# A rank for each chain, another order of weight tiles, and the last two doubling levels of a triangular inverse in array tiles

## The edit

Three things change. STREAM has another order of the same 28 tiles. RANK no longer gives one rank to all chains of a name: the n-th chain of a name has its own entry (conv3, fk2, unit1). And at levels 5 and 6 the products lt and tlt are computed only for the blocks that are filled: 8 products of 32x32 by 32 columns at level 5 and 4 of 64x64 by 64 columns at level 6, in place of 4 of 128x128 by 64 columns; VectorE copies or subtracts only those blocks, in two operations of 32 partitions at level 5 and in one of 64 partitions at level 6, and no longer multiplies by a mask.

```diff
@@ -61,8 +61,8 @@
 
 GKV = [("g" + "kv"[v], g) for g in range(GH) for v in range(2)]
 FKV = [("f" + "kv"[v], i) for i in range(FT) for v in range(2)]
-STREAM = [(tile[:-1], int(tile[-1])) for tile in """gk0 gv0 fk0 gk1 fq0 gq0 gv1 fv0 gq1 fq1 fq2 gq2 fq3 fk1 gk2 fv1 gv2 z0 z1 gk3 gv3 fk2 fv2 fk3 gq3 fv3 z2
-z3""".split()]
+STREAM = [(tile[:-1], int(tile[-1])) for tile in """gk0 gv0 fk0 gq1 fq0 gk1 gv1 fv0 gq0 fq2 fk1 fq1 fq3 gk2 gv2 fv1 gq2
+z0 z1 gk3 fk2 gv3 fv2 fk3 gq3 fv3 z2 z3""".split()]
 SPLIT = [m for m in STREAM if m in GKV or m in FKV]
 WSLOTS = 3
 
@@ -105,7 +105,8 @@
 
     out = [(("spread", g, h), 0, [("D", 1.4)])]
     for l in range(FIRST, LEVELS):
-        out += [(("lt", g, h, l), .85, [("D", .42)]), (("tlt", g, h, l), .85, [("D", .42)])]
+        pe, dv = (.5, .42) if l in (5,6,) else (.85, .42)
+        out += [(("lt", g, h, l), pe, [("D", dv)]), (("tlt", g, h, l), pe, [("D", dv)])]
         if l < LEVELS - 1:
             out.append((("tt", g, h, l), .44, [("A", .59)]))
         elif h == 1:
@@ -150,17 +151,19 @@
             "gate": ("rows",)}.get(step[0], step)
 
 
-RANK = {n: i for i, n in enumerate("""conv gdnout xa x split woutf fv scan negs z att out gates tail norm fk fq attout q mem ff load unit
-load_x main parts acc""".split())}
+RANK = {n: i for i, level in enumerate("""conv3 ; negs0 ; load_x0 conv1 conv5 ; unit2 ; fv0 ; parts0 ; fv2 ff0 ; out0 ; gdnout0 ; conv2 ; conv6 ; woutf0 ;
+conv7 ; conv4 fk3 scan0 ; fk0 ; tail0 ; load0 ; acc0 q0 att0 attout0 ; conv0 ; norm0 ; split0 ; unit3 ; fv1 ;
+fk1 fv3 ; xa0 unit0 unit1 ; z0 ; x0 ; gates0 fq0 fk2 mem0 ; main0""".split(";")) for n in level.split()}
 SLACK = 0.22
 
 
 def make_order():
 
-    streams = []
+    streams, count = [], {}
 
     def stream(name, steps, chained):
-        streams.append([RANK[name], list(steps), chained, 0])
+        count[name] = count.get(name, -1) + 1
+        streams.append([RANK[name + str(count[name])], list(steps), chained, 0])
 
     piece = 1.39
     main = []
@@ -932,12 +935,42 @@
             def lt(g, h, l):
                 if l == FIRST:
                     pe.wait_ge(sem["tm_spread"], nth("spread", g, h))
+                if l == 5:
+                    wait_free(pe, "lt", g, h, l)
+                    for c in range(4):
+                        for b in (1, 3):
+                            op = mm(bank("U%d" % h)[32 * b:32 * b + 32, 32 * c:32 * c + 32], ltT[g % 2][h][:, c, 32 * b:32 * b + 32],
+                                    tm[:, h, c, 32 * (b - 1):32 * b], start=True, stop=True)
+                    signal(op, "lt", g, h, l)
+                    return
+                if l == 6:
+                    wait_free(pe, "lt", g, h, l)
+                    for c in range(4):
+                        op = mm(bank("U%d" % h)[64:P, 64 * c:64 * c + 64], ltT[g % 2][h][0:64, c, 64:P], tm[0:64, h, c, 0:64],
+                                start=True, stop=True)
+                    signal(op, "lt", g, h, l)
+                    return
                 times4(("lt", g, h, l), bank("U%d" % h), lambda c: ltT[g % 2][h][:, c, :],
                        lambda c: tm[:, h, c, :].rearrange("p (n two s) -> p n two s", two=2, s=2 ** l)[:, :, 0, :], P // 2)
 
             def tlt(g, h, l):
                 if l == FIRST:
                     pe.wait_ge(sem["tmT_spread"], nth("spread", g, h))
+                if l == 5:
+                    wait_free(pe, "tlt", g, h, l)
+                    for c in range(4):
+                        for b in (1, 3):
+                            op = mm(bank("U%d" % h)[32 * b:32 * b + 32, 32 * c:32 * c + 32], tmT[:, h, c, 32 * b:32 * b + 32],
+                                    lt_t[:, h, c, 0:32], start=True, stop=True)
+                    signal(op, "tlt", g, h, l)
+                    return
+                if l == 6:
+                    wait_free(pe, "tlt", g, h, l)
+                    for c in range(4):
+                        op = mm(bank("U%d" % h)[64:P, 64 * c:64 * c + 64], tmT[64:P, h, c, 64:P], lt_t[64:P, h, c, :],
+                                start=True, stop=True)
+                    signal(op, "tlt", g, h, l)
+                    return
                 times4(("tlt", g, h, l), bank("U%d" % h), lambda c: tmT[:, h, c, :], lambda c: lt_t[:, h, c, :], P // 2)
 
             def tt(g, h, l):
@@ -1729,6 +1762,18 @@
                         ).then_inc(sem[done], 1)
 
             def lt(g, h, l):
+                if l == 5:
+                    dve.wait_ge(*full("lt", g, h, l))
+                    for b in (1, 3):
+                        p = slice(32 * b, 32 * b + 32)
+                        op = nc.vector.tensor_copy(lt_t[p, h, :, 0:32], four(bank("U%d" % h, P))[p])
+                    op.then_inc(out_of(("lt", g, h, l)), 1)
+                    return
+                if l == 6:
+                    dve.wait_ge(*full("lt", g, h, l))
+                    nc.vector.tensor_copy(lt_t[64:P, h, :, :], four(bank("U%d" % h, 2 * P))[64:P]
+                                          ).then_inc(out_of(("lt", g, h, l)), 1)
+                    return
                 c0 = C_LV + (l - 1) * (P // 2)
                 dve.wait_ge(*full("lt", g, h, l))
                 tt_(lt_t[:, h, :, :], four(bank("U%d" % h, 2 * P)), rep(cst[:, c0:c0 + P // 2], 4), ALU.mult
@@ -1736,6 +1781,17 @@
 
             def tlt(g, h, l):
                 dve.wait_ge(*full("tlt", g, h, l))
+                if l == 5:
+                    for b in (1, 3):
+                        p = slice(32 * b, 32 * b + 32)
+                        filled = tm[p, h, :, 32 * (b - 1):32 * b]
+                        op = tt_(filled, filled, four(bank("U%d" % h, P))[p], ALU.subtract)
+                    op.then_inc(out_of(("tlt", g, h, l)), 1)
+                    return
+                if l == 6:
+                    filled = tm[64:P, h, :, 0:64]
+                    tt_(filled, filled, four(bank("U%d" % h, 2 * P))[64:P], ALU.subtract).then_inc(out_of(("tlt", g, h, l)), 1)
+                    return
                 first = evens(tm[:, h, :, :], l)
                 tt_(first, first, four(bank("U%d" % h, 2 * P)).rearrange("p c (n s) -> p (c n) s", s=2 ** l), ALU.subtract
                     ).then_inc(out_of(("tlt", g, h, l)), 1)
```

## What the kernel has to compute

```
h  = rms_norm(x);  proj = h @ w_in          # FoX q|k|v, gates, GDN q|k|v, beta, decay, z
oA = forgetting_attention(fq, fk, fv, ...)  # 8 heads of 64
# gated delta rule, 4 heads of 128
gq, gk, gv = silu(causal_conv(...)), gq and gk with unit norm
L = where(strict, (k * beta) @ k.T * decay, 0)
T = inverse(I + L)                          # unit lower triangular
u = T @ v_beta;  w = T @ (k_beta * exp(gc))
scan over chunks: v_new = u - w @ state; o = ...; state = ...
x = x + concat(oA, oB) @ w_out
x = x + cross_attention(rms_norm(x), rms_norm(mem))
x = x + relu(rms_norm(x) @ w1)**2 @ w2
```

## Where the time went without the edit

| what | before |
|---|---|
| median of 3 runs | 647.41 us |
| profiled execution, its own time | 645.68 us |
| its span on the slowest core | 643.5 us (all cores 630.3 to 643.5) |
| TensorE matmuls (PE) | 560.5 us, 87% |
| TensorE weight loads (PEld) | 429.0 us, 67% |
| VectorE (DVE) | 380.9 us, 59% |
| ScalarE (ACT) | 252.4 us, 39% |
| GpSimd (POOL) | 27.4 us, 4% |
| chain that ended last | PE 77%, DVE 10%, DMA 6%, issue 3% |

### Profiler output for the unedited kernel

One profiled execution on the slowest core, in us unless ns is written; L12 is line 12 of the kernel. 1 busy time (PEld: TensorE's weight loads), 2 busy tenths in 40 slices (PEclk: granted clock), 3 DMA queues, 4 the chain that ended last, 5 costly groups with the idle time before them and its releaser, 6 DMA issues.

```text
span 643.5 us, 7367 instructions; the slowest of 8 cores (630.3 to 643.5 us)
## 1 busy us (share of the span) xinstructions
PE 560.5 (87%) x2782; PEld 429.0 (67%) x2790; DVE 380.9 (59%) x610; ACT 252.4 (39%) x467; POOL 27.4 (4%) x25
## 2 busy tenths in 40 slices
PE   2869985687999999799799999989896657999997
PEld 0538874466788987588577889865452243888885
DVE  5856889756655674657657645632212342688885
ACT  3246453523142141444432231332310342778873
POOL 3300007000000000000000000000000000000000
PEclk9979997988999999889799799989896968999999
DMA  7251120004010001201001000097304973599920
GB/s 226 94 173 66 34 98 25 9 33 165 0 34 2 2 33 35 65 34 66 2 33 34 34 33 2 8 324 289 131 0 154 326 304 114 208 327 327 361 101 33
DMA packets 9778, 69.72 MB, mean 108 GB/s; under 512 B 1136, under 2 KB 1392, under 8 KB 6800
## 3 DMA queue, kind: packets, MB, share of 16 engines
q1 hardware_dynamic: 9744, 69.26, 31.4%
HBM read 68.73 MB, written 0.52 MB: 108 GB/s over the span
## 4 chain that ended last, share of the span: by engine, by line
PE 77%; DVE 10%; DMA 6%; issue 3%; ACT 2%; POOL 1%; SPq 0%; DVEq 0%; ACTq 0%; POOLq 0%
PE ps L859 25%; PE ps L830 10%; PE ps L1148 7%; PE ps L1158 7%; PE ps L1063 5%; PE ps L824 4%; PE ps L1082 3%; PE ps L1050 3%; PE ps L1022 3%; DMA x_raw<-xt 2%; DMA block<-wblocks 2%; PE ps L1038 2%; PE ps L880 2%; PE ps L918 1%; PE ps L959 1%
## 5 line engine op out<-in xcount | busy, mean ns | idle before, releaser
L859 PE MATMUL ps<-x_hi,w_hi 128*128 128x512 f32 x256 | 109.1, 426 | 5.6 <-DVE w_lo L1643 4.7
L859 PE MATMUL ps<-x_hi,w_lo 128*128 128x512 f32 x256 | 102.9, 402 | 0.0
L859 PE MATMUL ps<-x_lo,w_hi 128*128 128x512 f32 x256 | 102.7, 401 | 0.0
L1919 DVE TENSOR_TENSOR part_lo<-block,part_hi 128x1024 fp32r<-128x1024 f32 x64 | 74.7, 1221 | 19.5 <-ACT part_hi L1452 19.5
L1452 ACT CAST part_hi<-block 128x1024 fp32r<-128x1024 f32 x64 | 62.9, 1045 | 7.0 <-PE ps L1148 3.7
L859 PEld LDWEIGHTS ps<-x_hi,w_hi 128*128 128x128 f32 x256 | 50.2, 196 | 15.9 <-DVE w_lo L1643 5.1
L859 PEld LDWEIGHTS ps<-x_hi,w_lo 128*128 128x128 f32 x256 | 49.7, 194 | 11.3
L859 PEld LDWEIGHTS ps<-x_lo,w_hi 128*128 128x128 f32 x256 | 50.0, 195 | 8.7 <-issue 0.2
L1063 PE MATMUL ps<-block,memT 128*128 128x512 f32 x64 | 32.2, 639 | 4.3 <-DMA block<-wblocks 2.3
L1369 ACT ACTIVATE probs<-ps,a_sc 128x1024 f32<-128x1024 f32 x8 | 8.9, 1116 | 51.2 <-DVE a_sc L1818 51.2
L1148 PE MATMUL ps<-part_hi,xg_hi 128*128 128x512 f32 x64 | 26.4, 413 | 2.4 <-DVE xg_lo L1880 2.4
(11 more groups left out here) (297 smaller groups left out, 1057.5 us busy)
## 6 DMA issues: line engine op xcount, KB each, us to landing
block<-wblocks SPq DMA_DIRECT2D x22, 2048.0 KB, 12.8
wraw<-wstream SPq DMA_DIRECT2D x28, 512.0 KB, 3.4
x_raw<-xt SPq DMA_DIRECT2D x8, 512.0 KB, 5.6
x_sq<-memtok SPq DMA_DIRECT2D x2, 512.0 KB, 5.1
memT<-memx SPq DMA_DIRECT2D x1, 1024.0 KB, 6.7
cst<-consts SPq DMA_DIRECT2D x1, 708.0 KB, 11.8
x_own<-x_mine SPq DMA_DIRECT2D x1, 512.0 KB, 18.9
out<-sq_t SPq DMA_DIRECT2D x2, 256.0 KB, 2.1
```

The costliest lines, as they stand in the source:

```text
L859: op = mm(bank(bank_of(last)), w[:, k, :], r[:, k, halves[h]], start=(k == 0 and a == 0), stop=(k == KT - 1 and a == 2))
L1919: tt_(part_lo[SLOT[B_FF + n // QUARTERS]][:, n % QUARTERS, :], raw_part(n), part_hi[:, n % HI_SLOTS, :].bitcast(F32), ALU.subtract).then_i ...
```

## Forecast, written ahead of the run

The prediction took TensorE to bound the stretch where the change acts. From 647 us it took 9 us for the array tiles and 5 us for the order, giving 633 us, with a range of 623 to 642 us.

## Measured

Change in run time: -9.4%.

The kernel after takes 585.89 us (median of 4 runs, 585.35 to 587.37), the kernel before 647.92 us beside it; the ratio is 0.9065, 95% interval 0.9031 to 0.9099. That is 62 us less (61 by the ratio), over four times the 14 us that were forecast.

The account below looks back on a forecast made before the run.

Parts of the forecast that it names:

- The bound by TensorE: 192 to 224 us: TensorE busy 31.80 of 32 us at clock 1.00, so a product's cost there comes off the time.
- The order's term: New tile order and a rank per chain: about a third of 14.6 us of TensorE waits filled, 5 us less.
- waits for vf and kf: TensorE's longest waits in the stretches with holes, for VectorE's conv and silu results: 8.7 and 5.9 us.
- The array tiles' term: Doubling levels 5 and 6: 32 steps at 0.6 us, 0.35 less each; 11 us less TensorE work, 9 on the path.
- a wait I had allowed for: In the stretch with holes a shorter product only lengthens the wait, so 9 of 11 us count on the path.
- The risk named on the other side: Later gk1 delays head 1's matrix; the pair's inverse opens a hole of some 15 us; then 655 us.

## Review

### Why the prediction was right in direction and wrong in size

**The main cause.** The kernel is 62 us faster because of the order of the work on TensorE, not because of less work. With the array tiles taken out and the new order kept step for step, the kernel took 591.4 us, 0.9128 of before; with the array tiles alone, in the old order, it took 0.9938. The order lets the chain of the delta rule, on which the output projection, the cross-attention and the MLP wait, end 59 us earlier: its last step (the masked products of q and k times the new values) started at 481.6 us and now starts at 422.5 us. What shows the delay best is one product, B, the inverted matrix times k, which the scan of the last head needs for its last four chunks. It stood 28.5 us behind the transpose that feeds it, and for some 16 of these TensorE multiplied the memory tokens by the cross-attention's weights, of which nothing ahead of the cross-attention has need. It now stands 3.4 us behind the transpose. With the old ranks and one name moved, so that the matrices go ahead of the memory products, B stood 5.8 us behind, the last step came 22 us earlier and the kernel took 632.3 us, some 15 us less. For the rest of the 56 us no single change of place was tested. What follows takes 64 and 61 us up to the MLP, and 98 and 100 us more to the end.

**Where the 59 us are.** Ahead of that last step TensorE was busy 424.9 us and waited 56.7; now it is busy 384.6 us and waits 37.9. Of the 40.3 us less of busy time, 17.8 us are memory products that have moved behind the step (32.0 us of them stood ahead of it, now 14.2), 6.9 us are the first half of the output projection, moved too, and about 12 us are the array tiles; the rest, under 4 us, I haven't told apart. The remaining 18.8 us are waits, 16.0 of them between 88 us and the first memory product (34.0 us before, 18.0 now). The moved work costs little where it is now: the stretch up to the MLP had 22.5 us without TensorE work and clock 0.76; it now has 6.7 us and clock 0.99. With the eight memory steps for the values and two transposes of the keys put ahead of the second half of the output projection, the kernel after took 603.25 us in one run, 17 us more. The place behind is worth that only once the chain ends early: in the old order, with the same eight steps (and one transpose) moved into the cross-attention, the kernel gained 3.7 us; the scan's waits then stood empty, one of them 5.8 us long.

**The bound by TensorE: right as a reading, wrong in what it was used for.** I took a stretch (192 to 224 us) with 31.80 of 32 us busy and clock 1.00 to mean that only less work, or a filled wait, could save time. TensorE was full, but partly with work that nothing waited for yet, while the product that the last scan needed stood 28.5 us behind the transpose that feeds it. Order alone can save such time, and it shows in no list of waits.

**The order's term: the step that failed.** I gave it 5 us, a third of the 14.6 us of waits for vf and kf. It was worth 56 us: with the new order and full products the kernel took 591.4 us. The waits that I took for its whole budget were neither all of the waits (83.0 us of the span had no TensorE work, and 16.0 us went in that stretch alone) nor the main lever, which is when the steps of the chain run. I named gk1, gk2 and gk3 as standing behind other tiles; in the new list only gk1 comes later (sixth in place of fourth); gk2 comes one place earlier and gk3 stays the twentieth. Apart, the pieces measured:

| kernel | time against before |
|---|---|
| ranks of its own for each chain alone | -27 us (0.9581) |
| order of weight tiles alone | -14 us (one run, 633.33 us; output wrong in this order) |
| both together, full products, old cost entered | -39 us (0.9399) |
| the same with 0.5 us entered for levels 5 and 6 | -56 us (0.9128) |
| and the array tiles in fact (the kernel after) | -61 us (0.9065) |

27 and 14 come near the 39 of both together, but the 14 rest on one run of a kernel with wrong output, so that the two add up is not shown. From the third line to the fourth there is a part that I didn't weigh at all: the cost entered in the model of the order, which changes no instruction and moved the time by 17.5 us.

**The array tiles' term: the work right, its worth too high.** I said 11 us less of TensorE's work and 9 us of it on the path. By the lines of these products the work fell from 63.8 to 51.7 us, 12.1 us. A level 5 step takes 0.37 us, less than the 0.6 us I gave it, a level 6 step 0.61 us. In time they were worth 4 us in the old order and 4 to 5.5 us in the new. In both the saving shrinks before the memory products start. In the old order these start at 428.0 us in place of 429.6 us: ahead of them all of TensorE's busy time falls by only 4.2 us, at clock 0.93 in place of 0.95, and the waits grow by 2.6 us. In the new order 6.5 us of 12.1 come through: the busy time falls by 8.4 us and the waits grow by 1.9 us, at clock 0.97 in both kernels. These are the slowest cores of one profile each. That a shorter product lengthens a wait I had allowed for, at 2 us; why the busy time falls by less than these products do is open.

**The risk named on the other side, a hole of some 15 us because head 1's matrix comes later: it didn't happen.** The later gk1 opened no hole: from 96 to 128 us TensorE is busy 23.5 us in after and was 19.7 us in before. The stretch has room on TensorE, so a tile brought later costs nothing there.

**The range.** 623 to 642 us rested on a saving of work and on a gain that I took to be bounded by two visible waits. A bound from the end would have been wider: in before, 22.5 us without TensorE work at clock 0.76 lay between the last step of the delta rule and the MLP, and I left that stretch out of the sum as untouched by the diff, though a change of ranks can reach every stretch.

### What to carry to other kernels

When one engine is busy nearly all the time, ask of the chain that the rest waits for when each of its steps could have run and when it did: an engine that is busy with the wrong work shows no wait. Keep work that nothing waits for until the stretch that has nothing else; here 14 us of products cost 17 us ahead of the cross-attention and were hidden inside it, though moving them there first, with the chain still late, gave only 3.7 us. If a program picks the order greedily, a change of any entered cost is a change of the whole order, and has to be timed by itself, apart from what the cost stands for.

The Trainium skill (Perfetto Trace Analysis, Optimization Strategy) says that where the most-contended engine changes over time, interleaving the regimes may help beside optimizing each. This case agrees for the stretch up to the MLP: with the memory products inside the cross-attention it takes 60.7 us, with eight steps of them put ahead 79.7 us.

### What the runs showed that I had not expected

- Small array tiles were cheap even between full ones. 16 records with 32 columns took 0.37 us, 23 ns each, and the first went in 0.33 us after the full product before it; with full products in the same order, a full one follows there after 0.23 us. The Trainium skill (TensorEngine Tiling (Array Packing), Key Properties) says that a change of the tiling mode drains TensorE; what can be seen of it here is about 0.1 us.
- The same instructions in two orders differed by 17.5 us, more than the array tiles, the only part of the change with less work, gave in either order (4 to 5.5 us).
- What a low granted clock costs in a stretch with waits: the second half of the output projection, the same 16 records, took 9.93 us in before, where TensorE had waited 5.1 and 0.8 us just ahead of it, and 7.13 us in after, where it had waited 0.35 us:

```profile
489.65 9.93 PE L1082 MATMUL ps<-block,mixT 128*128 128x512 f32 x16 [0.78 <-DVE mixT L1857]
434.12 7.13 PE L1115 MATMUL ps<-block,mixT 128*128 128x512 f32 x16 [0.35 <-DVE mixT L1913]
```

In before the granted clock was 0.50, the lower of the two levels (1.2 and 2.4 GHz), for the first 5 us of it and 0.93 for the rest; in after it was 1.00. Over the whole stretch up to the MLP it was 0.76 before and 0.99 after.
